# Attention with the probabilities as weights of the value products, and one pair of key tiles in sixteen exponentiated on GpSimd

### What is the reference?

```python
s = einsum(q_nope, k_nope) + einsum(q_rope, k_rope)
p = softmax(float32(s) * 96 ** -0.5)       # over all 4096 keys
y_mla = einsum(p, v)                       # 64 columns for each head
```

### What was edited?

POOL gets an instruction for each item, after its DMA issues: the constant e^(1/sqrt(96)) to the power of the raw scores of the item's 16th pair, which DVE has copied from a PSUM buffer of its own to SBUF. ACT keeps 15 pairs an item, with two PSUM buffers of scores in place of three. In the value products the probabilities are now the weights (128 queries) and 64 value columns with one of ones are moving, so the result has queries on partitions; DVE normalises it with a reciprocal of 128x4, and PE transposes the rows of two heads back. Query projections, key and value steps and transposes share one bank; the 12 steps are spread over six items, two in each.

```diff
+NACT = NPAIR - 1
 LA = 2
-KV_AT = (3, 4, 5, 6, 7, 9, 10, 11, 12, 13, 14, 15)
+VW = 66
+Q_AT, TR_AT, KV_AT = 3, 11, (6, 13)
...
-    T["VA"] = [sb(es, "VA%d" % i, [128, NT, 128], BF16) for i in range(2)]
+    T["VA"] = [sb(es, "VA%d" % i, [128, NT, VW], BF16) for i in range(2)]
     T["QT"] = [sb(es, "QT%d" % i, [128, 512], BF16) for i in range(2)]
+    T["OB"] = sb(es, "OB", [128, NT, 128], BF16)
     T["tq1"] = sb(es, "tq1", [128, 512], F32)
     T["tq2"] = sb(es, "tq2", [128, 512], F32)
-    T["rinv"] = sb(es, "rinv", [128, 512], F32)
+    T["rinv"] = sb(es, "rinv", [128, 2, 4], F32)
     T["PTp"] = [sb(es, "PTp%d" % i, [128, 1024], BF16) for i in range(3)]
+    T["PTo"] = sb(es, "PTo", [128, 1024], BF16)
+    T["base"] = sb(es, "base", [128, 1], F32)
+    T["sco"] = sb(es, "sco", [128, 1024], F32)
...
     pool.dma_start(out=H["out"], in_=H["x"]).then_inc(S["st_x"], 16)
+    pool.memset(T["base"][:], math.exp(96.0 ** -0.5)).then_inc(S["m_base"], 1)
+    pool.wait_ge(S["m_base"], 1)
+    for qi in range(NITEM):
+        pool.wait_ge(S["m_sb"], qi + 1)
+        if qi > 0:
+            pool.wait_ge(S["m_pvo"], qi)
+        pool.tensor_tensor(out=T["PTo"][:], in0=T["base"][:].to_broadcast([128, 1024]), in1=T["sco"][:], op=ALU.pow).then_inc(S["m_po"], 1)
     pool.wait_ge(S["wsc"], 16 * 45)
...
+    def key_tile(qi, kt, bank):
+        h = qi // NQ
+        return pe.matmul(bank, lhsT=T["KT"][h % 2][0:96, kt * 128:(kt + 1) * 128], rhs=T["QT"][qi % 2][0:96, :], start=True, stop=True)
+
+    def value_tile(qi, kt, P, first, last):
+        for q in range(4):
+            o = pe.matmul(PS[6][:, q * 65:(q + 1) * 65], lhsT=P[:, q * 128:(q + 1) * 128], rhs=T["VA"][qi // NQ % 2][:, kt, 0:65], start=(first and q == 0), stop=last, skip_group_check=True)
+        return o
...
+        if n >= 2:
+            pe.wait_ge(S["m_p"], n - 1)
         for i in range(2):
-            kt = 2 * p + i
-            o = pe.matmul(PS[2 * (n % 3) + i][:, :], lhsT=T["KT"][h % 2][0:96, kt * 128:(kt + 1) * 128], rhs=T["QT"][qi % 2][0:96, :], start=True, stop=True)
+            o = key_tile(qi, 2 * p + i, PS[2 * (n % 2) + i][:, :])
         o.then_inc(S["m_sc"], 1)
+
+    def values(n):
+        qi, p = divmod(n, NACT)
+        pe.wait_ge(S["m_p"], n + 1)
+        if p == 0 and qi > 0:
+            pe.wait_ge(S["m_o"], qi)
+        for i in range(2):
+            o = value_tile(qi, 2 * p + i, T["PTp"][n % 3][:, i * 512:(i + 1) * 512], p == 0 and i == 0, False)
+        o.then_inc(S["m_pv"], 1)
+
+    def scores_odd(qi):
+
+        if qi > 0:
+            pe.wait_ge(S["m_sb"], qi)
+        for i in range(2):
+            o = key_tile(qi, 2 * NACT + i, PS[4 + i][:, :])
+        o.then_inc(S["m_sco"], 1)
+
+    def values_odd(qi):
+        pe.wait_ge(S["m_po"], qi + 1)
+        for i in range(2):
+            o = value_tile(qi, 2 * NACT + i, T["PTo"][:, i * 512:(i + 1) * 512], False, i == 1)
+        o.then_inc(S["m_pvo"], 1)
...
-    for n in range(NITEM * NPAIR):
-        qi, p = divmod(n, NPAIR)
+    for n in range(NITEM * NACT):
+        qi, p = divmod(n, NACT)
         h, qg = divmod(qi, NQ)
-        if n + LA < NITEM * NPAIR:
+        if p == 0:
+            scores_odd(qi)
+        if n + LA < NITEM * NACT:
             scores(n + LA)
-        pe.wait_ge(S["m_p"], n + 1)
-        if p == 0 and qi >= 2:
-            pe.wait_ge(S["m_o"], qi - 1)
-        if p == 0 and qg == 4 and h + 1 < 8:
-            pe.wait_ge(S["m_kvT"], 12 * (h + 2))
-        for i in range(2):
-            kt = 2 * p + i
-            o = pe.matmul(PS[6 + qi % 2][:, :], lhsT=T["VA"][h % 2][:, kt, :], rhs=T["PTp"][n % 3][:, i * 512:(i + 1) * 512], start=(kt == 0), stop=(kt == NT - 1))
...
+        values(n)
+        if p == NACT - 1:
+            values_odd(qi)
+        if ("q", qi + 1) in turn and p == Q_AT:
             q_proj(qi + 1)
-        if qg == 3 and h + 1 < 8 and p in KV_AT:
-            j = KV_AT.index(p)
-            if j == 0:
-                pe.wait_ge(S["m_o"], qi)
-            else:
-                pe.wait_ge(S["m_kvT"], 12 * (h + 1) + j)
-            if p == 9:
-                pe.wait_ge(S["m_qT"], qi + 2)
-            kv_step(h + 1, j, PS[6 + (qi + 1) % 2])
+        if p in KV_AT and ("kv", h + 1, 2 * qg + KV_AT.index(p)) in turn:
+            kv_step(h + 1, 2 * qg + KV_AT.index(p))
+        if p == TR_AT and ("t", qi - 1) in turn:
+            turn_rows(qi - 1)
...
 def m_act(act, T, S):
     scale = 96.0 ** -0.5
-    for n in range(NITEM * NPAIR):
+    for n in range(NITEM * NACT):
         act.wait_ge(S["m_sc"], n + 1)
         if n >= 3:
             act.wait_ge(S["m_pv"], n - 2)
-        act.activation(out=T["PTp"][n % 3][:], in_=T["PSP"][n % 3][:, :], func=AF.Exp, scale=scale).then_inc(S["m_p"], 1)
+        act.activation(out=T["PTp"][n % 3][:], in_=T["PSP"][n % 2][:, :], func=AF.Exp, scale=scale).then_inc(S["m_p"], 1)
...
+    def rows_out(qi):
+        h, qg = divmod(qi, NQ)
+        dve.wait_ge(S["m_side"], turn["t", qi])
+        dve.tensor_copy(out=T["ymlaT"][:, h // 2, qg * 512:(qg + 1) * 512], in_=T["PSB"][:, 0:512]).then_inc(S["m_free"], 1)
+
+    def normed(qi):
+        h, qg = divmod(qi, NQ)
+        pv = PS[6][:, 0:260].rearrange("p (q c) -> p q c", c=65)
+        ri = rinv[:, qi % 2, :].unsqueeze(2)
+        dve.wait_ge(S["m_pvo"], qi + 1)
+        if qi >= 2:
+            dve.wait_ge(S["m_o"], qi - 1)
+        dve.reciprocal(out=ri, in_=pv[:, :, 64:65]).then_inc(S["m_rinv"], 1)
+        dve.wait_ge(S["m_rinv"], qi + 1)
+        dve.tensor_tensor(out=T["OB"][:, 4 * qg:4 * qg + 4, 64 * (h % 2):64 * (h % 2) + 64], in0=pv[:, :, 0:64], in1=ri.to_broadcast([128, 4, 64]), op=ALU.mult).then_inc(S["m_o"], 1)
...
+        dve.wait_ge(S["m_sco"], qi + 1)
+        if qi > 0:
+            dve.wait_ge(S["m_po"], qi)
+        dve.tensor_copy(out=T["sco"][:], in_=T["PSP"][2][:, :]).then_inc(S["m_sb"], 1)
...
-        dve.reciprocal(out=rinv[ro, :], in_=pv[rs, :]).then_inc(S["m_rinv"], 1)
-        dve.wait_ge(S["m_rinv"], qi + 1)
-        dve.tensor_tensor(out=T["ymlaT"][ro, h // 2, qg * 512:(qg + 1) * 512], in0=pv[ro, :], in1=rinv[ro, :], op=ALU.mult).then_inc(S["m_o"], 1)
+        if ("kv", h + 1, 2 * qg) in turn:
+            kv_out(h + 1, 2 * qg)
+        if qi > 0 and ("t", qi - 1) in turn:
+            rows_out(qi - 1)
+        if ("kv", h + 1, 2 * qg + 1) in turn:
+            kv_out(h + 1, 2 * qg + 1)
+        normed(qi)
+    rows_out(NITEM - 1)
```

More of the change, by code:

```diff
@@ L614, with m_uses, add @@
 NITEM = 8 * NQ
+NACT = NPAIR - 1
 LA = 2
-KV_AT = (3, 4, 5, 6, 7, 9, 10, 11, 12, 13, 14, 15)
+VW = 66
+Q_AT, TR_AT, KV_AT = 3, 11, (6, 13)
+def m_uses():
+    turn = {}
+    def add(*key):
+        turn[key] = len(turn) + 1
+    for j in range(12):
+        add("kv", 0, j)
+    add("q", 0)
+    for qi in range(NITEM):
+        h, qg = divmod(qi, NQ)
+        for p in range(NPAIR):
+            if p == Q_AT and qi + 1 < NITEM:
+                add("q", qi + 1)
+            if p in KV_AT and h + 1 < 8 and 2 * qg + KV_AT.index(p) < 12:
+                add("kv", h + 1, 2 * qg + KV_AT.index(p))
+            if p == TR_AT and qi > 0 and (qi - 1) // NQ % 2 == 1:
+                add("t", qi - 1)
+    add("t", NITEM - 1)
+    return turn
 def m_tiles(T, sb, es):
@@ L679, in m_pe, with kv_step @@
 def m_pe(pe, T, S):
-    PS = T["PS"]
+    PS, turn = T["PS"], m_uses()
+    side = PS[7]
     wkvv = T["wkv2"][:].rearrange("p (h c) -> p h c", c=128)
-    def kv_step(h, j, bank):
+    def kv_step(h, j):
+        pe.wait_ge(S["m_free"], turn["kv", h, j] - 1)
         if j < NQ:
-            pe.matmul(bank[0:64, :], lhsT=wkvv[:, h, 0:64], rhs=T["ckvnT"][:, j * 512:(j + 1) * 512], start=True, stop=True).then_inc(S["m_kv"], 1)
+            o = pe.matmul(side[0:64, :], lhsT=wkvv[:, h, 0:64], rhs=T["ckvnT"][:, j * 512:(j + 1) * 512], start=True, stop=True)
         else:
@@ L688, in kv_step, with turn_rows @@
                 t = (j - NQ) * 8 + i
-                o = pe.matmul(bank[:, i * 64:(i + 1) * 64], lhsT=T["ckvnT"][:, t * 128:(t + 1) * 128], rhs=wkvv[:, h, 64:128], start=True, stop=True)
-            o.then_inc(S["m_kv"], 1)
+                o = pe.matmul(side[:, i * 64:(i + 1) * 64], lhsT=T["ckvnT"][:, t * 128:(t + 1) * 128], rhs=wkvv[:, h, 64:128], start=True, stop=True)
+        o.then_inc(S["m_side"], 1)
     def q_proj(qi):
         h, qg = divmod(qi, NQ)
+        pe.wait_ge(S["m_free"], turn["q", qi] - 1)
         for k in range(2):
-            o = pe.matmul(PS[6 + qi % 2][:, :], lhsT=T["wq"][:, k, h, :], rhs=T["cqnT"][:, k, qg * 512:(qg + 1) * 512], start=(k == 0), stop=(k == 1))
-        o.then_inc(S["m_q"], 1)
+            o = pe.matmul(side[:, :], lhsT=T["wq"][:, k, h, :], rhs=T["cqnT"][:, k, qg * 512:(qg + 1) * 512], start=(k == 0), stop=(k == 1))
+        o.then_inc(S["m_side"], 1)
+    def turn_rows(qi):
+        qg = qi % NQ
+        pe.wait_ge(S["m_free"], turn["t", qi] - 1)
+        pe.wait_ge(S["m_o"], qi + 1)
+        for i in range(4):
```

(112 more changed lines are left out.)

### What did one profiled run look like?

The page is one execution under the profiler, slowest core; times in us unless marked ns, Lnnn a source line. Parts: engine busy times, 40 slices in busy tenths (PEclk is TensorE's granted clock), DMA queues, the critical chain, the costliest instruction groups (busy, mean ns, idle before and its releaser), DMA issues. The chain is left out here.

```text
span 2769.4 us, 35274 instructions; the slowest of 8 cores (2746.5 to 2769.4 us)
## 1 busy us (share of the span) xinstructions
PE 2215.2 (80%) x10690; PEld 990.6 (36%) x10880; DVE 1349.5 (49%) x1575; ACT 1478.3 (53%) x1933; POOL 597.7 (22%) x381
## 2 busy tenths in 40 slices
PE   0233464569999999999999969479999999999997
PEld 0211122223333333333333347134434444443443
DVE  4757745535454454545454457143453525445252
ACT  1021122158989989898989957223343333424232
POOL 0099910131000000000000079022212122221222
PEclk9666576779999999999999989799999999999998
DMA  6072332299997600000000051544343544534343
GB/s 118 1 131 70 103 86 92 45 94 109 105 160 105 28 1 1 1 1 1 1 1 1 1 183 38 142 138 126 107 122 103 126 130 119 136 99 115 114 99 73
DMA packets 296388, 223.17 MB, mean 81 GB/s; under 512 B 205792, under 2 KB 237280, under 8 KB 292704
## 3 DMA queue, kind: packets, MB, share of 16 engines
q1 hardware_dynamic: 211168, 159.56, 23.1%
q0 software_dynamic: 63776, 59.15, 16.4%
q10 hardware_dynamic: 21264, 2.20, 0.6%
HBM read 204.01 MB, written 78.63 MB: 102 GB/s over the span
## 5 line engine op out<-in xcount | busy, mean ns | idle before, releaser
L765 ACT ACTIVATE PTp<-psa 128x1024 bf16<-128x1024 f32 x1024 | 951.9, 1087 | 62.7 <-PE psa L707 56.3
L707 PE MATMUL psa<-QT,KT 96*128 96x512 bf16 x2048 | 615.0, 381 | 3.2 <-DVE QT L796 3.2
L740 PE MATMUL psa<-PTp,VA 128*128 128x512 bf16 x1965 | 593.7, 379 | 11.5 <-DVE VA L784 4.0
L1385 PE MATMUL psa<-c_hT,wg 128*128 128x512 bf16 x1506 | 360.0, 379 | 4.3 <-DMA wg<-wsc 2.8
L1177 ACT ACTIVATE gth<-psa,bgh 128x512 f32<-128x512 f32 x192 | 132.1, 688 | 344.2 <-PE psa L1385 344.2
L878 POOL TENSOR_TENSOR AT<-pat,Vt 128x2048 bf16<-128x2048 bf16 x32 | 114.3, 3605 | 921.2 <-POOLq L1477 913.9
L825 DVE RECIPROCAL rinv<-psa 64x512 f32<-64x512 f32 x64 | 214.7, 3355 | 194.4 <-PE psa L740 194.1
L707 PEld LDWEIGHTS psa<-QT,KT 96*128 96x128 bf16 x2048 | 192.6, 97 | 244.7 <-issue 21.3
L740 PEld LDWEIGHTS psa<-PTp,VA 128*128 128x128 bf16 x2048 | 167.4, 97 | 309.9 <-issue 217.8
L1289 PE MATMUL psa<-c_hT,wz 128*128 128x512 bf16 x1007 | 236.8, 382 | 25.0 <-DMA wz<-wsc 22.3
L1385 PEld LDWEIGHTS psa<-c_hT,wg 128*128 128x128 bf16 x1536 | 150.2, 98 | 184.3 <-issue 3.2
(11 more groups left out here) (218 smaller groups left out, 2482.4 us busy)
## 6 DMA issues: line engine op xcount, KB each, us to landing
wg<-wsc SPq DMA_DIRECT2D x192, 256.0 KB, 2.7
wz<-wsc SPq DMA_DIRECT2D x64, 512.0 KB, 4.6
xt<-x SPq DMA_DIRECT2D x32, 512.0 KB, 4.7
out<-ot POOLq DMA_DIRECT2D x32, 512.0 KB, 7.5
wsc<-w_in POOLq DMA_DIRECT2D x40, 256.0 KB, 26.7
hsc<-hT SPq DMA_DIRECT2D x8, 1024.0 KB, 6.1
c_hT<-hsc SPq DMA_DIRECT2D x8, 1024.0 KB, 6.9
osc<-ymlaT POOLq DMA_DIRECT2D x8, 512.0 KB, 5.1
```

What stands on the lines that cost most here:

```text
L707: o = pe.matmul(PS[2 * (n % 3) + i][:, :], lhsT=T["KT"][h % 2][0:96, kt * 128:(kt + 1) * 128], rhs=T["QT"][qi % 2][0:96, :], start=True, s ...
L740: o = pe.matmul(PS[6 + qi % 2][:, :], lhsT=T["VA"][h % 2][:, kt, :], rhs=T["PTp"][n % 3][:, i * 512:(i + 1) * 512], start=(kt == 0), stop= ...
L765: act.activation(out=T["PTp"][n % 3][:], in_=T["PSP"][n % 3][:, :], func=AF.Exp, scale=scale).then_inc(S["m_p"], 1)
L1385: o = pe.matmul(PS[G_BANK[n % 3]][:, :], lhsT=T["wg"][n % 3][:, k, :], rhs=T["chT"][c % 2][:, k, :], start=(k == 0), stop=(k == 7))
```

### What were the times without the change?

| what | before |
|---|---|
| time, median of 3 runs | 2762.66 us (2762.35 to 2764.59) |
| profiled execution, its own time | 2771.01 us |
| its span, slowest core | 2769.4 us |
| busy in the whole span: PE / ACT / DVE / POOL | 2215.2 / 1478.3 / 1349.5 / 597.7 us |
| first exponential starts, last one ends | 583.93 us, 1598.45 us |
| exponentials: 1024, busy | 951.9 us |
| reciprocals (64x512 f32), 64, busy | 214.7 us |
| a POOL multiply of 128x512 f32, mean of 64 | 1263 ns |
| granted PE clock, 640 to 1500 us | 0.99 of full |

### Did it help?

Change in run time: +355.5%.

The changed kernel takes 12601.88 us (median of 3 runs, 12495.57 to 12661.13) against 2762.66: a ratio of 4.5554, 95% interval 4.5239 to 4.5868. The profiled execution spans 12599.8 us. Some executions, whatever the kernel, run in a slower state in which the cores of a die are granted a lower clock (0.76 on four cores and 0.90 on the others in an execution of 3079 us, with a multiply for the power); the times in this document are of the other executions.

A forecast was written before the change was run, and what follows sets the result against it. ACT was taken to bound attention: resuming at 699, plus 924 for exponentials and 28 for item ends, it ends near 1651 us against 1598, +53. Forecast 2815 us, 8 times in 10 between 2755 and 2900.

The forecast's parts named there:

- I take a power at 8 us: POOL's power in each attention item: assumed to take 8 us, so that ACT resumes at about 699 us.
- ACT bounds attention: Attention stage: ACT sets the pace, 21 exponentials following each other in 19.44 us, 0.926 us each.
- a power of more than about 12 us: Way to much slower: such a power on POOL would set the attention item's length itself; slower overall had 0.78.
- the floor of 2.5: Lower limit for POOL's power: twice the f32 multiply of 1263 ns, 2.5 us.
- POOL's queue before the first power: Attention's start: POOL's last DMA issues at 688.07 us; ACT stands from about 602 to 699, losing 97 us.
- Two score buffers in place of three: Attention loop: an exponential must end before the scores two ahead start; 0.98 us each, 924 us for the remaining 943.
- The odd products at an item's end: At each of 63 item ends, these and the single collecting bank add about 0.45 us, 28 us in all.
- the prediction's other terms: Without the power: ACT stands about 80 us, then 943 exponentials at 0.98 us and 63 item ends at 0.45.
- the 59 us of the exponentials saved: Gain in attention: 64 exponentials leave ACT at 0.926 us each, 59 us.

### Why was the prediction wrong: the price of a power?

The main cause: POOL's power of a 128x1024 tile takes 163.2 us, 64 times in a row, and the item waits for it. With only the operation exchanged for a multiply, everything else kept (the item's 16th pair then has no true exponentials), the instruction took 1.89 us and the kernel 2852 us in place of 12602. With the power of half the elements and a multiply of the other half, the power took 81.92 us and the kernel 7352.

- **The step that failed: "I take a power at 8 us".** It was a guess between a floor, twice a f32 multiply of 128x512, and the 12 us that an item has room for. It was 20 times too low, and with it fell the sentence that the sum stood on, that ACT bounds attention: POOL was at its powers for 10446 of the 10648 us from the start of the first to the end of the last. The direction was right, and the prediction named the mechanism, but as a case apart: a power of more than about 12 us would set the item's length itself. Its range of 8 in 10 left that case out, as it ended at 2900 us. The item became 163.2 + 3.2 = 166.4 us, against 15.9 before ((1598.45 - 583.93) / 64).
- **The trace of before had a power.** The last stage takes 32 of them on POOL, of 128x1, each right behind an add of a constant, also of 128x1 (the two lines' instructions: ns min / median / max):

```profile
L1079 POOL TENSOR_SCALAR sso<-sso x32: 216/218/224, 1914.4 to 2755.7; 128x1 f32<-128x1 f32 x32
...
L1085 POOL TENSOR_TENSOR sso<-sso,mhalf x32: 555/567/573, 1914.8 to 2756.1; 128x1 f32<-128x1 f32 x32
```

  With one element for each partition the power took 349 ns more than the add. These rows give no slope. If all of the 349 ns were a fixed cost, 1024 elements would take an estimated 2.9 us (the floor of 2.5 and 0.35); if all of it went with the elements, 357 us (1024 x 0.349). A range read from them would have held the 163.2 us that came; 8 us lies close to its lower end.
- **A floor from another operation is no price.** The multiply of the same tile took 1.89 us, even under the predicted floor of 2.5; the power costs 86 times that. The Trainium skill (GPSIMD Engine Reference, "3.1 Elementwise — side-by-side cycle accounting") gives 4497 ns for an f32 add of 2048 elements, by which 1024 would be an estimated 2.2 us. It has no figure for a power, and the run with the multiply bears it out for a simple operation alone.
- **POOL's queue before the first power: right.** The prediction had ACT stand from about 602 us, since POOL's DMA issues come first in its order. With the multiply for the power ACT stood 86 us, from 599.82 to 685.86 (predicted: 97, with 8 us of power in it); with the power 239 us.
- **Two score buffers in place of three: the size was right.** Predicted were 0.98 us for an exponential, from the chain exponential, weight load, scores, start; with the multiply 15 of them took 14.61 us, 0.974 each, where 21 took 19.44 us before, 0.926 each. The odd products at an item's end cost 0.33 us, predicted 0.45; an item took 14.94 us. That the two buffers are the cause is argued from this agreement; no run kept three.
- **Missed: a slow stretch from 690 to 850 us, in which PE waited for its instructions.** With the multiply ACT made 113 exponentials there, against 163 before and 158 in the next 160 us; PE stood 37.8 us at no wait that the list of waits shows, in pieces of up to 8 us. With ACT taking all 16 pairs and POOL none, ACT made 123, and PE stood 28.8 us. That is most of the 47 us by which the kernel with the multiply lay above the 2805 us that the prediction's other terms gave. The turned products need more instructions: 17152 weight loads stand where 10880 stood before, and the queue that brings instructions moved 2.44 MB against 1.57. With the multiply each of PE's ten pauses over 1.2 us in the stretch ends 0.9 to 1.5 us after a 16 KB packet of that queue has ended. That the packets came late because the DMA engines were full (share 1.02 in the stretch, 0.39 in the next) is argued; no run took that load away, and the kernel before had the same load (1.07) without such pauses.

So even a power at a multiply's price would not have paid: the multiply in its place left the kernel 3.3% slower, and the turned products with all exponentials on ACT were 1.5% slower.

### What carries over to other kernels?

Price an operation by that operation: find an instance of it on that engine in the trace, before taking a simpler one's rate, and let the range reach from "all of it fixed" to "all of it for each element"; if there is none, the range must hold the case that it is far dearer. Work that is handed to an idle engine waits behind all that the engine's own queue holds; 86 us here, more than the 59 us of the exponentials saved. And a buffer taken from three to two seems to put the whole hand-over into the loop: 0.974 against 0.926 us, 46 us over 960 exponentials, most of those 59.

### What did the runs show of the hardware?

- A power on POOL costs 159 ns for each element of a row of 128 partitions, the same in all 64 instructions (163213 to 163262 ns), and a multiply 1.85 ns (1892 / 1024).
- While POOL raises 1024 elements, DVE's sum of two SBUF operands takes 77.4 us in place of 0.68; its products with one operand in PSUM go on at 0.69. The sum ended 82.86 us after the power's start (5004.83 + 77.36 - 4999.33), half-way through. With the power of 512 it was not held in any of the 64 items (0.68 us; 5.4 us after the power's start in the item read). It looks as if DVE is held until POOL's last 512 elements are read, but that was not tried further. It was off the path: the power went on for 80 us more. The Trainium skill (SBUF — State Buffer, "SBUF: two separate sides") says that a DVE operation with two SBUF inputs and a GpSimd operation that reads SBUF exclude each other for the whole instruction; the kinds of operation agree with the trace of the changed kernel, the length does not, and with the power of 512 nothing was held.
- Instructions come in packets of 16 KB on a DMA queue of their own, 149 of them in the changed kernel, 149 also without POOL's part, 96 in the kernel before; so the growth goes with PE's instructions. From 690 to 850 us, while the DMA engines moved 23 MB (22 before), they came 9 to 18 us apart with the multiply, and PE paused for them; in the kernel before they came 24 to 32 us apart, and PE's one pause over 1.2 us there was a wait for DVE.
